# Prompt attention and cross attention of a decoder step: units of one head become units of two heads

**Trace summary.** One profiled execution on the slowest core, in us unless ns is written; L12 is line 12 of the kernel. 1 busy time (PEld: TensorE's weight loads), 2 busy tenths in 40 slices (PEclk: granted clock), 3 DMA queues, 4 the chain that ended last, 5 costly groups with the idle time before them and its releaser, 6 DMA issues.

```text
span 2439.2 us, 37526 instructions
## 1 busy us (share of the span) xinstructions
PE 2232.2 (92%) x12808; PEld 1809.7 (74%) x12808; DVE 1606.9 (66%) x3389; ACT 882.3 (36%) x1407; POOL 1041.5 (43%) x968
## 2 busy tenths in 40 slices
PE   6988789899778969969999995999999999999998
PEld 3534445366674549969999995888888888888886
DVE  1333986187112336888899982688878888888775
ACT  2115234122122222245555562343334333343343
POOL 1001003442110012207877725787878777773221
PEclk9988679899878669989999997999999999999999
DMA  5000001545434024148888877499998989999983
GB/s 194 10 9 18 1 4 49 155 138 166 132 139 164 1 90 163 44 147 231 221 227 241 235 239 263 161 327 357 341 357 319 342 323 349 330 327 332 327 281 116
DMA packets 240121, 479.95 MB, mean 197 GB/s; under 512 B 49249, under 2 KB 141794, under 8 KB 238562
## 3 DMA queue, kind: packets, MB, share of 16 engines
q1 hardware_dynamic: 161666, 314.60, 38.2%
q0 software_dynamic: 71680, 144.69, 18.3%
q10 hardware_dynamic: 6624, 18.88, 2.2%
HBM read 436.26 MB, written 41.80 MB: 196 GB/s over the span
## 4 chain that ended last, share of the span: by engine, by line
PE 51%; DVE 3%; DMA 2%; ACT 1%; issue 0%; POOL 0%; SPq 0%; POOLq 0%; ACTq 0%
PE psC L2216 30%; PE psC L2233 19%; PE psC L2204 2%; DMA rU<-in_peer_uT 1%; DVE Ul L2042 1%; ACT Uh L1962 0%; DVE gi L1392 0%; DMA gates<-gst 0%; DVE ohC L2058 0%; DVE gv L1389 0%; DVE cand L1396 0%; DVE wide L1455 0%; DVE ohI L2055 0%; SPq L1850 0%; POOL stD L1949 0%
## 5 line engine op out<-in xcount | busy, mean ns | idle before, releaser
L2216 PE MATMUL psC<-xh,Uh 128*128 128x256 f32 (+1 forms) x2048 | 611.5, 299 | 44.8 <-DVE Ul L2042 42.9
L2216 PE MATMUL psC<-xl,Uh 128*128 128x256 f32 (+1 forms) x2048 | 605.9, 296 | 0.0
L2216 PE MATMUL psC<-xh,Ul 128*128 128x256 f32 (+1 forms) x2048 | 605.4, 296 | 0.0
L2216 PEld LDWEIGHTS psC<-xh,Uh 128*128 128x128 f32 x2048 | 387.4, 189 | 57.8 <-issue 25.5
L1911 POOL DMA_INDIRECT ring<-in_peer_v,idxV x256 | 293.8, 1148 | 246.9 <-DVE h L2099 133.8
L2216 PEld LDWEIGHTS psC<-xh,Ul 128*128 128x128 f32 x2048 | 387.9, 189 | 5.8
L2216 PEld LDWEIGHTS psC<-xl,Uh 128*128 128x128 f32 x2048 | 387.3, 189 | 0.0
L2042 DVE TENSOR_TENSOR Ul<-rU,Uh 128x1024 fp32r<-128x1024 f32 x256 | 312.2, 1221 | 89.8 <-ACT Uh L1962 88.6
L1919 POOL DMA_INDIRECT aS<-acts,idxA x256 | 313.7, 1225 | 79.6 <-issue 77.7
L2099 DVE SCALAR_TENSOR_TENSOR h<-ring,wS,h 128x1024 f32<-128x1024 f32 x256 | 327.7, 1287 | 10.4 <-DMA ring<-in_peer_v,idxV 10.1
L1962 ACT ACTIVATE Uh<-rU 128x1024 fp32r<-128x1024 f32 x256 | 270.0, 1055 | 131.1 <-DMA rU<-in_peer_uT 128.2
(11 more groups left out here) (305 smaller groups left out, 3341.7 us busy)
## 6 DMA issues: line engine op xcount, KB each, us to landing
rU<-in_peer_uT SPq DMA_DIRECT2D x256, 512.0 KB, 5.1
rV<-in_peer_v SPq DMA_DIRECT2D x128, 512.0 KB, 5.4
gr<-gates SPq DMA_DIRECT2D x32, 640.0 KB, 7.6
arena<-in_poolM SPq DMA_DIRECT2D x128, 128.0 KB, 2.1
acts<-stage SPq DMA_DIRECT2D x32, 512.0 KB, 5.3
gates<-gst ACTq DMA_DIRECT2D x6, 2048.0 KB, 8.5
wraw<-in_w_pq SPq DMA_DIRECT2D x16, 512.0 KB, 3.5
gates<-zeros SPq DMA_DIRECT2D x4, 2048.0 KB, 8.8
```

Source lines behind the costliest of these rows:

```text
L2216: last = M(bank(6 + k, hi - lo), a[:, at, c], x[:, d, lo:hi], start=(d == 0 and a is Uh and x is xh), stop=(d == KD - 1 and x is xl))
```

**Old kernel.**

| | us |
|---|---|
| Median of 3 runs (2435.57 to 2438.84) | 2436.02 |
| The profiled execution | 2440.92 |
| Its span, from first to last instruction | 2439.2 |
| Prompt MLA units, first scores to last copy out | 242.5 to 361 |
| Prompt DSA units | to 421 |
| Cross attention, first scores to the last copy out | 805 to 864 |

**Task.**

```
# prompt, 512 tokens, blocks of 128 queries
MLA:   8 heads, dense causal attention over the prompt's own keys
DSA:   8 heads (2 groups of key and value), attention over the 128 best keys of each query,
       the best by an indexer score: top_k(where(causal, score, -inf), 128)
p = softmax(s * scale);   o = p @ v
h += W_o [ MLA | DSA ]
# later, after the sample tokens' attention over their paged caches
h += cross_attend(RMSNorm(h), mem)       # 4 heads, 256 memory keys, prompt and sample tokens
h += PEER(RMSNorm(h))                    # 128^2 experts, 8 retrieval heads
```

**Modification.** A unit now holds two heads and the pipeline has 32 self units and 9 cross units. The two heads' scores go to two neighbouring PSUM banks (pairs 0,1 and 2,3), one maximum, one scaling by minus the scale and one reciprocal serve both, and both heads' outputs go to the two partition halves of one bank (6 or 7) which one copy of 128 partitions takes out. DSA's pairs take one head of each group, so that the two products use rows 0 to 63 and 64 to 127. Transposes go to bank 4 + j and `PT[:, j]`, one buffer for each head where there were two alternating ones. For the first 24 units the multiplication by the reciprocal is done by ScalarE (two `Copy` activations with a scale) in place of VectorE. The top-k keeps its 24 parts on steps 0 to 23. TensorE's order within a step becomes scores, values, transposes. The indexer key pages wait for 16 units in place of 32.

```diff
-        SELF = [("mla", t, i) for i in range(8) for t in range(4)] + \
-               [("dsa", t, i) for t in range(4) for i in range(8)]
-        CROSS = [("mem", t, i) for t in range(4) for i in range(4)] + [("smp", 4, g) for g in range(2)]
+        SELF = [("mla", t, n) for n in range(4) for t in range(4)] + \
+               [("dsa", t, n) for t in range(4) for n in range(4)]
+        CROSS = [("mem", t, n) for t in range(4) for n in range(2)] + [("smp", 4, 0)]
+        N_MLA = 16
+        N_TOP = 24
...
-                    eng.wait_ge(S["at_oe"], 4 * 8)
+                    eng.wait_ge(S["at_oe"], N_MLA)
...
# ScalarE
             def softmax_exp(i, u):
...
-                nc.scalar.activation(Pr[:, i % 3, 0:L], bank(i % 2, L), ACT.Exp, bias=sm[:, 100 + i:101 + i],
-                                     scale=scale_of(u), accum_out=sm[:, 200 + i:201 + i])\
-                    .then_inc(S["at_exp"], 1)
+                for j in range(2):
+                    nc.scalar.activation(probs_of(i, u)[:, j], scores_of(i, u)[:, j], ACT.Exp,
+                                         bias=sm[:, 100 + 2 * i + j:101 + 2 * i + j], scale=scale_of(u),
+                                         accum_out=sm[:, 200 + 2 * i + j:201 + 2 * i + j]).then_inc(S["at_exp"], 1)
+            def softmax_scale(i, u):
+                act.wait_ge(S["at_r"], i + 1)
+                for j in range(2):
+                    p = probs_of(i, u)[:, j]
+                    nc.scalar.activation(p, p, ACT.Copy, scale=sm[:, 300 + 2 * i + j:301 + 2 * i + j])\
+                        .then_inc(S["at_Pa"], 1)
             def probs_out(i, u):
...
+                for j in range(2):
+                    act.wait_ge(S["at_T"], 2 * i + j + 1)
+                    if i >= 1:
+                        act.wait_ge(S["at_O"], i)
+                    nc.scalar.activation(PT[:, j, 0:L], bank(4 + j, L), ACT.Copy).then_inc(S["at_PT"], 1)
             def attention(lo, hi):
                 for s in range(lo, hi + 2):
                     if s < hi:
                         softmax_exp(s, UNITS[s])
+                    if lo <= s - 1 < min(hi, N_TOP):
+                        softmax_scale(s - 1, UNITS[s - 1])
                     if s - 2 >= lo:
                         probs_out(s - 2, UNITS[s - 2])
...
# VectorE
-                V.reduce_max(sm[:, i:i + 1], bank(i % 2, L), AX).then_inc(S["at_c"], 1)
+                V.reduce_max(sm[:, 2 * i:2 * i + 2], scores_of(i, u), AX).then_inc(S["at_c"], 1)
...
             def softmax_norm(i, u):
+                dve.wait_ge(S["at_exp"], 2 * i + 2)
+                V.reciprocal(sm[:, 300 + 2 * i:302 + 2 * i], sm[:, 200 + 2 * i:202 + 2 * i]).then_inc(S["at_r"], 1)
+                if i >= N_TOP:
+                    dve.wait_ge(S["at_r"], i + 1)
+                    for j in range(2):
+                        p = probs_of(i, u)[:, j]
+                        V.tensor_scalar(p, p, sm[:, 300 + 2 * i + j:301 + 2 * i + j], None, ALU.mult)\
+                            .then_inc(S["at_P"], 1)
             def heads_out(i, u):
...
+                    last = V.tensor_copy(dst, o[:, 0:P])
...
# TensorE
+            def turn_probs(i, u):
...
+                for j in range(2):
+                    if i >= 1:
+                        pe.wait_ge(S["at_PT"], 2 * (i - 1) + j + 1)
+                    for a in range(L // P):
+                        last = TR(bank(4 + j, P, a * P), probs_of(i, u)[:, j, a * P:(a + 1) * P], ident)
+                    last.then_inc(S["at_T"], 1)
...
                 for k in range(nk):
+                    for j in range(2):
...
+                        last = M(bank(6 + i % 2, P, p0=64 * j, p1=64 * j + 64), v, PT[:, j, k * P:(k + 1) * P],
+                                 start=(k == 0), stop=(k == nk - 1), skip_group_check=True)
             def attention(lo, hi):
                 for s in range(lo, hi + 3):
                     if s < hi:
                         scores(s, UNITS[s])
+                    if s - 3 >= lo:
+                        values(s - 3, UNITS[s - 3])
                     if lo <= s - 2 < hi:
                         turn_probs(s - 2, UNITS[s - 2])
-                    if s - 3 >= lo:
-                        values(s - 3, UNITS[s - 3])
```

More of the change, by code:

```diff
@@ L737, in heads_out @@
+                if i >= N_TOP:
[4 more added lines that the diff above has]
+                            .then_inc(S["at_P"], 1)
             def heads_out(i, u):
-                kind, t, hd = u
+                kind, t, n = u
                 dve.wait_ge(S["at_O"], i + 1)
[L740 to L747, removed]
-                else:
[L750 to L756, removed]
@@ L758, in attention @@
+                last.then_inc(S["at_oe"], 1)
             def attention(lo, hi):
@@ new lines, in scores @@
+                    pe.wait_ge(S["at_exp"], 2 * (i - 1))
+                if kind == "dsa":
+                    pe.wait_ge(S["mask_done"], t + 1)
+                b = 2 * (i % 2)
+                if kind == "smp":
+                    for c in range(2):
+                        for j in range(2):
+                            for b4 in range(4):
+                                bb = 4 * j + b4
+                                last = M(bank(b + j, L, p0=32 * b4, p1=32 * b4 + 32),
+                                         bdx[:, c, bb, :, :].rearrange("p n t -> p (n t)"), xc[:, bb, c, :],
+                                         start=(c == 0), stop=(c == 1), skip_group_check=True)
@@ new lines, in scores @@
+                for j in range(0 if kind == "smp" else 2):
+                    H = slice(64 * j, 64 * j + 64)
+                    if kind == "mla":
+                        last = M(bank(b + j, L), qh[:, 2 * n + j, toks(t)], khs[n // 2][:, (2 * n + j) % 4, 0:L],
+                                 start=True, stop=False)
+                    elif kind == "dsa":
+                        last = M(bank(b + j, L), dqT[H, n, toks(t)], kT[H, 2, 0:L], start=True, stop=False)
+                    else:
+                        last = M(bank(b + j, L), qxT[H, n, toks(t)], mkT[H, n, :], start=True, stop=True)
@@ L1087, in scores @@
+                for j in range(2):
+                    if kind == "mla":
+                        last = M(bank(b + j, P, L - P), id16[:], causal16[:], start=False, stop=True)
+                    elif kind == "dsa":
+                        last = M(bank(b + j, L), id16[:], mb16[:, t, 0:L], start=False, stop=True)
                 last.then_inc(S["at_S"], 1)
@@ L1090, in turn_probs @@
                 L = keys_of(u)
[L1091 to L1096 removed]
+                if i < N_TOP:
+                    pe.wait_ge(S["at_Pa"], 2 * i + 2)
+                else:
+                    pe.wait_ge(S["at_P"], 2 * (i - N_TOP) + 2)
@@ L1098, in values @@
+                for j in range(2):
+                    if i >= 1:
[3 more added lines that the diff above has]
+                    last.then_inc(S["at_T"], 1)
             def values(i, u):
-                kind, t, hd = u
-                L = keys_of(u)
-                nk = L // P
-                pe.wait_ge(S["at_PT"], i + 1)
+                kind, t, n = u
```

91 lines of the change are left out of this document (40 added, 51 removed).

**Outcome.** Change in run time: -2.4%.

The changed kernel takes **2377.87 us** in the median of 4 runs (2376.05 to 2379.51), against 2436.97 us for the kernel before beside it: a ratio of 0.9757, 95% interval 0.9742 to 0.9771, or 59 us less. 2385 was forecast, with a range of 2367 to 2418. The profiled execution took 2379.51 us, with a span of 2377.8, 61.4 us under that of the kernel before.

A forecast was written before the change was run, and what follows sets the result against it. Bounds: VectorE with the top-k in MLA, TensorE at the high clock in DSA and the low in cross attention. MLA 39 plus cross attention 12 make 51 us off 2440.9; with the median 4.9 lower, 2385 us, range 2367 to 2418.

The forecast's parts named there:

- MLA, the main term: MLA stage: halving its steps from 32 to 16 ends it at 321.5 instead of 360.8, 39 us earlier.
- ScalarE's chain: MLA steps: VectorE's copy out waits for ScalarE's exponentials, scalings and copies; charged 5 us, bounds 0 and 19.
- The low clock: MLA stage: two to three steps slowed by TensorE at 1.2 GHz, 2 us each; charged 5 us, bounds 0 and 30.
- Keys, not DSA: Start of the sample part: set by MLA's end through SyncE's 54 key pages; DSA out at 382.5, 8 us ahead.
- The alternative for no overlap: DSA stage: without two heads' products side by side it ends at 397.5 and the sample part starts 6 us later.
- What overlap is worth in DSA: DSA stage: 512-key steps take 3.6 us with overlap, 5.66 without; by the skill's PSUM rule overlap is worth nothing.
- Cross attention: Cross attention: eight two-head units take 25 us in place of 40.7, gain 15.6, less 3.5 back; net 12 us.
- with the clock up: Cross attention with TensorE's clock up: VectorE limits a step at 2.0 us, which gives a gain of 20.
- The tail: End of cross attention: the sample unit waits for two heads' exponentials, normalisations and copies, giving 3.5 us back.
- the low clock holds: Rival, MLA and DSA: TensorE at 1.2 GHz binds MLA's steps at 5.4 us; gain 18, 2418 us; chance 0.15.
- slower: Rival, MLA and DSA: TensorE at 1.2 GHz with heads in series, MLA steps 6.6 us; 2486 us; chance 0.06.
- All goes well: Rival, MLA and cross attention: 2.4 GHz throughout, copies never late, MLA out at 311.5; gain 69, 2367 us; chance 0.15.

The follow-up runs named there:

- e4: The changed kernel with one round of the prompt's top-k per part instead of two, so half the top-k is left out: 2372.95 us in one run.
- e7: The changed kernel with half of the prompt's top-k left out and the normalisation back on VectorE for all units: 2367.19 us in one run.
- e1: The changed kernel with SyncE issuing 8 instead of 9 of each sequence's 16 indexer key pages, GpSimd the rest: 2369.2 us, ratio 0.9722.
- e5: The changed kernel with DSA units of two heads of one key group, whose products cannot run beside each other: 2382.95 us, ratio 0.9771.
- e3: The changed kernel with the prompt's cross attention pairs on one half of the rows, not side by side: 2384.21 us, ratio 0.9784.
- e2: The changed kernel with the normalisation back on VectorE for all units, two-head units kept: 2383.39 us, ratio 0.9774.
- e9: The kernel before, with each cross attention score and value product doubled on the other half of TensorE's rows or columns: 2422.28 us, ratio 0.9936.
- e6: e1 with the copy out of a unit moved behind the next unit's top-k part on VectorE: 2370.34 us, ratio 0.9728.
- e8: The kernel before, with eight more bfloat16 products of 128 columns in each step of its cross attention: 2450.89 us, ratio 1.0052.

**Why the prediction came out.**

**MLA, the main term.** Right in mechanism and nearly in size: 39 us forecast for the indexer, 44.3 measured. Of the 5 us missed, 3.6 lie in MLA's end (317.9 against 321.5) and 1.3 in the queue (67.5 against 68.8). The step was forecast near 4.1 (its own terms, 3.6 and 10 us over sixteen steps, make 4.2) and is 4.0. The sum of VectorE's rows, 3.53 a step times 1.02, makes 3.6; the two waits add 4.9 / 16 and 3.0 / 16 us, together 4.1. This view of the changed kernel holds the engines' busy time in these steps:

```profile
245.00:309.00 64.00, 50.16 (x294) 33.55 (x294) 53.27 (x163) 40.92 (x127) 0.00 (x0) 0.77 0.00 1
```

ScalarE's chain was charged at 5 us and VectorE waited 4.9. That the sums agree so well is luck in part: 4.0 was charged to the first eight steps and 1.2 to the next eight, where 1.75 and 2.45 came (and 0.72 in the step behind them). The scaling being dearer than charged did not show, since ScalarE is busy 40.92 / 16 = 2.56 us a step where 2.78 was charged. The low clock was charged at 5 us as well, and the wait ahead of the maximum is 3.0, all but 0.8 of it before 267; the granted clock was 0.50 from 240 to 260 and 0.89 from 260 to 270, but that it caused this wait is argued and not shown. That VectorE alone makes the rest is too simple: by e4, 1.06 us a step taken from it shorten the step by 0.33, and by e7 the two engines are near balance.

**Keys, not DSA.** Right: e1 moves the indexer with the pages, e5 shows the slack. DSA was out at 375.6 instead of 382.5, and the steps with scores of 512 keys took (362.54 - 351.99) / 3 = 3.52 us where 3.6 was worked out. The alternative for no overlap, 6 us later, is e5's number too, but by accident: 2.8 of its 6.0 are MLA's later end, and DSA without overlap took 12 us more where 15 were worked out.

**What overlap is worth in DSA.** The steps with scores of 512 keys take (373.97 - 359.63) / 3 = 4.78 us in e5 and 3.52 in the changed kernel. In the last steps, where no scores are left, TensorE waits 0.83 us for ScalarE's copy with and without overlap, yet the step falls from 3.79 us (copies out at 386.31 and 390.10 in e5) to 2.95 (372.35 and 375.30). The Trainium skill's "PSUM Bottleneck" section in "TensorEngine Tiling (Array Packing)" says that the copy out of PSUM may become the limit. That is seen in part: the copy's wait stays, but overlap is worth 0.84 us there, where the prediction had drawn from this rule that it would be worth nothing; the measurement decides.

**Cross attention: the term that was mis-sized.** "Eight take 25 in place of 40.7, a gain of 15.6": it took 19.4, a gain of 21.4. The working kept the clock at 1.2 GHz throughout. What that would have given can be estimated from the timelines above: from the changed kernel's fourth unit at 766.28, five units at 3.53 (the mean of its two at the low clock) end at 783.9, 23.1 us after the start; from e3's sixth unit at 777.22, three at 4.89 end at 791.9, 31.6 after its start. So of the 21.4 us some 9 come with pairs in series (31.6 in place of 40.7), 8.5 with side by side, and 3.7 with the clock, which rose 14 us into the stage. These shares are estimates for these two executions; where the clock rises after 7 us, as in e2 and e5, its share is larger. The term missed 1.9 us by its unit price and 3.7 by the clock, and it gave the whole of its gain to the products side by side, which bring under half. That such products themselves can raise the clock (e9) was not in it. The case "with the clock up", priced at 20 (its own terms, 40.7 - 16 - 3.5, make 21), is near what came, but by luck: its step of 2.0 us was to hold for all eight units, and the clock was up for the last third of the stage. The tail (the sample units, from their scores to the output projection, 18.8 us before and 21.5 after) gave back 21.5 - 18.8 = 2.7 us, 3.5 forecast. Net 18.7 against 12.

**The sum.** 51 forecast, 61.4 measured in the span: 5 from MLA, 6.7 from cross attention, less 1.3 lost later. The median of the changed kernel lies 1.6 us under its profiled execution, where the forecast took 4.9 off, so by this accident 2385 missed by 7 us where the span missed by 10. Of the rivals, "the low clock holds" failed in MLA at 4.0 against 5.4 a step, and "slower" at 4.0 against 5.9. "All goes well" named the right direction for cross attention, but its MLA, free of waits, was out at 311.5; e4 and e6 show that those waits are real.

In e8 TensorE shows no idle time in 54 us at 1.2 GHz. The Trainium skill's section "A second HAM failure mode: psum-queue depth-cycling" ("TensorE: Matmul & The Clock Gate") blames idle moments between groups of products for a swinging clock. By e8 such moments, as far as the trace can show them, are not what kept this stage slow; the MLA stage's swinging is not decided by any run. The prediction held DSA's steady 1.00 "with the same kind of gaps" against this rule, but that reading is wrong: TensorE was idle for 0.36 of 60 us there and for 26 of 119 in MLA.

**What to carry to other kernels.**

Ask what the end of a stage releases before pricing the stage: here 54 DMA issues behind MLA's last copy out were worth more than the DSA stage that looked like the end. Products that use half of TensorE's rows or columns should be issued in pairs on different halves, since a pair takes the time of one, and in one stage here (e9) the clock rose with it; and a stage's price at the present clock is not a price of the changed stage. When a second engine takes work over, check with the donor's work halved whether the donor was the limit: near balance the move is worth little.

**What the hardware showed that was not expected.**

- Doubling every score and value product of a stage, on the idle half of the array, made the kernel 14.5 us faster (e9): the granted clock rose from 0.50 to 1.00 about 10 us into the stage. Serial bfloat16 products that lengthened the step by 0.97 us left it at 0.50 for 54 us with TensorE without idle time (e8).
- Two products on different halves of the rows begin within 0.01 us and take no longer than one: 0.79 us at the low clock, 0.48 at the high (e9).
- The changed kernel's cross attention met the rise of its clock after 13 to 14 us in five executions and after some 7 in two others (e2, e5), with the same code.
- ScalarE's scaled copy from SBUF to SBUF is dearer than its copy out of PSUM, 722 against 594 ns at 512 columns in the changed kernel.
